# A hybrid decoder layer on eight cores: token projections by batch of 32, and a second batch's recurrent products placed behind the first output product

## The edit

Logits, `yb` and `ya` are computed for each batch of 32 tokens in four column groups, so that batch b stands in columns 256 b to 256 b + 255 of each bank. Batch 1's `ya` products are no longer done with batch 0's: product 0 stands behind the transposes of the recurrent half, product 1 behind the first output product, and 2 to 7 behind the collection of batch 0's statistics; only these release the ring's buffers. The pool half of the merge is scaled, transposed and copied for itself, batch 0's between the recurrences of chunks 5 and 6, and added to the recurrent half in one VectorE operation. Batch 1's output product has one tile between query transposes and scores and seven behind the scores. On ScalarE the decays and tanhs of chunks 4, 6 and 7 are put between copies of gate units; on VectorE the squares of the decays come as early as they can (those of chunks 6 and 7 into spare chunks of `X`), and the masks are built later.

```diff
-OUT_ORDER = (0, 1, 4, 5, 2, 3, 6, 7)
+OUT_ORDER = tuple(range(8))
...
+            def batch_tile(kind, k, b, out, stationary, start, stop):
+
+                tile = ring[:, ring_slot((kind, k)), :]
+                for g in range(GROUPS):
+                    last = mm(out[g * BATCH:(g + 1) * BATCH, :], stationary[:, b * BATCH:(b + 1) * BATCH],
+                              tile[:, g * GC:(g + 1) * GC], start=start, stop=stop)
+                return last
+
+            def batches_product(kind, k, bank, stationary, total):
+                pe.wait_ge(*ring_full((kind, k)))
+                for b in range(2):
+                    last = batch_tile(kind, k, b, ps[:, bank, b * GC:(b + 1) * GC], stationary,
+                                      k == 0 and b == 0, k == total - 1 and b == 1)
+                last.then_inc(used, 1)
+
             def logits_of(fill):
                 for kind, k in logits(fill):
-                    own_product(kind, range(k, k + 1), GLA_BANK if kind == "gla" else GLB_BANK, own_rows, C)
+                    batches_product(kind, k, GLA_BANK if kind == "gla" else GLB_BANK, own_rows(k), C)
...
-            own_product("yb", range(POOL_GROUPS), YB_BANK, lambda g: mixt[:, g, :], POOL_GROUPS)
-
-            pe.wait_ge(alpha_ready, 1)
-            pe.wait_ge(ri_evac, 4 * C)
-            for b in range(2):
+            for g in range(POOL_GROUPS):
+                batches_product("yb", g, YB_BANK, mixt[:, g, :], POOL_GROUPS)
+
+            def input_residual(b):
                 for k in QUERY_ORDER:
                     mm(ps[k // 2 * BATCH:(k // 2 + 1) * BATCH, O_BANK[b], k % 2 * P:(k % 2 + 1) * P],
                        own_rows(k)[:, b * BATCH:(b + 1) * BATCH], alpha_ident[:, :], start=k % 2 == 0, stop=False)
 
-            def merged_out(j):
-                return ps[:, MGT_BANK[j // 2], j % 2 * P:(j % 2 + 1) * P]
+            def ya_tile(c, b):
+                pe.wait_ge(*ring_full(("ya", c)))
+                return batch_tile("ya", c, b, ps[:, YA_BANK, b * GC:(b + 1) * GC], yat[:, c, :], c == 0, c == C - 1)
+
+            def half_transposed(bank, source, b):
+
+                for j in range(2):
+                    at = b * GC + j * P
+                    last = nc.tensor.transpose(ps[:, bank, at:at + P], source[:, at:at + P], ident[:, :])
+                return last
+
+            pe.wait_ge(alpha_ready, 1)
+            pe.wait_ge(ri_evac, 4 * C)
+            input_residual(0)
+            def second_batch(c):
+                ya_tile(c, 1).then_inc(used, 1)
 
             for c in range(C):
+                if c == C - 2:
+                    pe.wait_ge(thb_ready, 1)
+                    half_transposed(PMGT_BANK, thb, 0).then_inc(pool_done, 1)
                 pe.wait_ge(ya_ready, c + 1)
-                own_product("ya", range(c, c + 1), YA_BANK, lambda k: yat[:, k, :], C)
-            pe.wait_ge(thb_ready, 1)
-            for j in range(HD // P):
-                mm(merged_out(j), thb[:, j * P:(j + 1) * P], ident[:, :], start=j % 2 == 0, stop=False)
-            for b in range(2):
-                pe.wait_ge(mrg_ready, b + 1)
-                for j in (2 * b, 2 * b + 1):
-                    last = mm(merged_out(j), tha[:, j * P:(j + 1) * P], ident[:, :], start=False, stop=j % 2 == 1)
-                last.then_inc(mgt_done, 1)
-
-            def chunk_of(t):
-
-                def rows(k):
-                    at = (k % 4) * P + (k // 4) * OWN
-                    return t[:, at:at + OWN]
-                return rows
-
-            pe.wait_ge(mgt_act, 1)
+                last = ya_tile(c, 0)
+            last.then_inc(ya_done, 1)
+            input_residual(1)
+            pe.wait_ge(mrg_ready, 1)
+            half_transposed(MGT_BANK[0], tha, 0).then_inc(mgt_done, 1)
+            second_batch(0)
+
+            def merged_rows(b, k):
+                at = b * GC + k % 2 * P + k // 2 * BATCH
+                return mgt[:, at:at + BATCH]
+
             pe.wait_ge(wo_in, 16 * C)
-            merged_rows = chunk_of(mgt)
 
             def grouped(bank, stationary, moving, start, stop):
 
                 return last
 
             def output_product(b, ks):
+                pe.wait_ge(mgt_ready, b + 1)
                 for k in ks:
-                    if b == 0 and k == 2:
-                        pe.wait_ge(mgt_dve, 1)
-                    last = grouped(O_BANK[b], merged_rows(k)[:, b * BATCH:(b + 1) * BATCH], wo[:, k, :], False,
-                                   k == OUT_ORDER[-1])
+                    last = grouped(O_BANK[b], merged_rows(b, k), wo[:, k, :], False, k == OUT_ORDER[-1])
...
             output_product(0, OUT_ORDER).then_inc(o_done, 1)
-            output_product(1, OUT_ORDER[0:1])
-            pe.wait_ge(mask_ready, GROUPS + 1)
+            pe.wait_ge(thb_ready, 2)
+            half_transposed(PMGT_BANK, thb, 1).then_inc(pool_done, 1)
+            second_batch(1)
+            pe.wait_ge(same_ready, 1)
             collected(0)
-            output_product(1, OUT_ORDER[1:4])
+            for c in range(2, C):
+                second_batch(c)
             normal_transposes(0)
             query_product(0, 0)
-            output_product(1, OUT_ORDER[4:5])
+            pe.wait_ge(mrg_ready, 2)
+            half_transposed(MGT_BANK[1], tha, 1).then_inc(mgt_done, 1)
             query_transposes(0)
-            output_product(1, OUT_ORDER[5:6])
+            output_product(1, OUT_ORDER[0:1])
             scores(0)
-            output_product(1, OUT_ORDER[6:8]).then_inc(o_done, 1)
+            output_product(1, OUT_ORDER[1:8]).then_inc(o_done, 1)
...
+            pe.wait_ge(mask_ready, GROUPS)
...
+            gates_out(2, (0,))
             weight_high(11)
-            gates_out(2, range(3))
+            gates_out(2, (1,))
+            decayed(4)
+            gates_out(2, (2,), (0,))
             xc_high(7)
+            gates_out(2, (2,), (1,))
+            decay_tanh(4)
             gates_out(2, (3,))
-            decay(4)
             decay(5)
 
-            gates_out(3, (0, 1))
+            gates_out(3, (0,))
             decayed(6)
-            gates_out(3, (2,))
+            gates_out(3, (1,))
+            decayed(7)
+            gates_out(3, (2,), (0,))
             decay_tanh(6)
+            gates_out(3, (2,), (1,))
+            decay_tanh(7)
             gates_out(3, (3,))
-            decay(7)
             for c in range(4, C):
                 multiplier(c)
+            act.wait_ge(*multiplied("glb"))
+            act.wait_ge(ya_ready, 3)
+            S_.activation(thb[:, :], ps[:, GLB_BANK, :], ACT.Tanh, scale=0.5).then_inc(th_ready, 1)
             act.wait_ge(*multiplied("gla"))
-            act.wait_ge(ya_ready, 3)
             S_.activation(tha[:, :], ps[:, GLA_BANK, :], ACT.Tanh, scale=0.5).then_inc(th_ready, 1)
-            act.wait_ge(*multiplied("glb"))
-            S_.activation(thb[:, :], ps[:, GLB_BANK, :], ACT.Tanh, scale=0.5).then_inc(th_ready, 1)
-            act.wait_ge(mgt_done, 1)
-            S_.activation(mgt[:, 0:QUARTERS], ps[:, MGT_BANK[0], 0:QUARTERS], ACT.Copy, scale=0.5).then_inc(mgt_act, 1)
+
+            def pool_half_kept(b):
+                cols = slice(b * GC, (b + 1) * GC)
+                act.wait_ge(pool_done, b + 1)
+                S_.activation(thb[:, cols], ps[:, PMGT_BANK, cols], ACT.Copy, scale=0.5).then_inc(pool_kept, 1)
+
+            pool_half_kept(0)
+            ch.done(S_.activation(lam[:, 11, 1:2], lam[:, 11, 0:1], ACT.Sqrt))
...
             deviation_of(0)
+            pool_half_kept(1)
             even_chunks(0)
...
+            def square_of(c):
+                return X[:, SQUARE_CHUNK[c], :] if c in SQUARE_CHUNK else RT[:, c % 4, :]
+
+            def decay_square(c):
+
+                dve.wait_ge(a_done, c + 1)
+                if c not in SQUARE_CHUNK:
+                    dve.wait_ge(th_done, c + 1)
+                ch.done(V.tensor_tensor(square_of(c), A[:, c % 4, :], A[:, c % 4, :], ALU.mult))
+
             def squared_multiplier(c):
 
                 if c in SQUARED:
-                    dve.wait_ge(a_done, c + 1)
                     dve.wait_ge(th_done, c + 1)
-                    ch.done(V.tensor_tensor(RT[:, c % 4, :], A[:, c % 4, :], A[:, c % 4, :], ALU.mult))
                     ch.wait()
                 else:
                     dve.wait_ge(a2_done, c + 1)
                 starts = A[:, c % 4, 0:N].rearrange("p (m t) -> p m t", t=OWN)[:, 1:1 + RESETS, 0:1]
                 ch.done(V.tensor_tensor(starts, starts, cut.unsqueeze(2), ALU.mult))
-                V.scalar_tensor_tensor(M[:, c % 4, :], RT[:, c % 4, :], 1.0, M[:, c % 4, :], ALU.add, ALU.mult)\
+                V.scalar_tensor_tensor(M[:, c % 4, :], square_of(c), 1.0, M[:, c % 4, :], ALU.add, ALU.mult)\
...
             for c in (4, 5):
                 gated_input(c)
-            for c in (4, 5):
+                decay_square(c)
                 squared_multiplier(c)
             for c in (6, 7):
+                decay_square(c)
```

(67 more changed lines are left out.)

## The computation

```python
xr, gate_r, xp, g_logits = split(h @ w_in)                  # 1024, 1024, 512, 2048 wide
y_a = rglru_branch(xr, gate_r, ...) @ w_proj_a              # conv, gates, recurrence over time, GeLU gate
y_b = pool_branch(xp, ...) @ w_proj_b                       # trailing means over 2, 4, 8, 16 tokens
gates = sigmoid(g_logits)
merged = gates[..., :1024] * y_a + gates[..., 1024:] * y_b
h = layer_norm(ALPHA * h + merged @ w_out, ln1_g, ln1_b)

q = (h @ w_q).reshape(N, 8, 2, 128)                         # PEER: product-key retrieval
s = einsum("nhpd,hpkd->nhpk", q, sub_keys)                  # 2 x 128 scores for each of 8 heads
# the 16 best of each half, then of their sums: ids and softmax weights, 128 a token
u, v = expert_u[ids], expert_v[ids]                         # of 16384 experts, 1024 wide each
ffn = sum over ids of wts * gelu(u . h) * v
out = layer_norm(ALPHA * h + ffn, ln2_g, ln2_b)[meta tokens dropped]
```

## The kernel as it stood

| | before |
|---|---|
| time, median of 3 runs (lowest, highest) | 364.65 us (362.7, 379.31) |
| profiled execution: its time, span of the slowest core | 363.04 us, 361.2 us |
| span of the eight cores | 358.1 to 361.2 us |
| TensorE matmuls busy | 237.4 us (66%) |
| VectorE busy | 244.5 us (68%) |
| ScalarE busy | 129.2 us (36%) |
| GpSimd busy | 85.2 us (24%) |
| DMA | 111.23 MB, mean 308 GB/s |
| chain that ended last | DMA 38%, PE 29%, DVE 16%, issue 7%, POOL 4%, ACT 4% |

### Profiler output for the unedited kernel

One profiled execution on the slowest core, in us unless ns is written; L12 is line 12 of the kernel. 1 busy time (PEld: TensorE's weight loads), 2 busy tenths in 40 slices (PEclk: granted clock), 3 DMA queues, 4 the chain that ended last, 5 costly groups with the idle time before them and its releaser, 6 DMA issues.

```text
span 361.2 us, 5380 instructions; the slowest of 8 cores (358.1 to 361.2 us)
## 1 busy us (share of the span) xinstructions
PE 237.4 (66%) x2002; PEld 142.1 (39%) x2002; DVE 244.5 (68%) x613; ACT 129.2 (36%) x275; POOL 85.2 (24%) x95
## 2 busy tenths in 40 slices
PE   5699999999999999755265666085332253333763
PEld 5476799895997354341021121032010010000431
DVE  2879979597787952958994445975567964444453
ACT  3888338868769712233210100311131200000001
POOL 0000000000041300533245324056332183333400
PEclk9899999999999999965567555569555555555599
DMA  7999999999999998599999999999999999999991
GB/s 181 321 317 314 316 333 326 317 327 285 285 273 308 329 320 285 181 280 322 340 328 337 331 338 339 339 324 334 331 336 337 311 336 335 342 339 334 342 301 40
DMA packets 22491, 111.23 MB, mean 308 GB/s; under 512 B 3088, under 2 KB 3504, under 8 KB 14400
## 3 DMA queue, kind: packets, MB, share of 16 engines
q0 software_dynamic: 10928, 72.37, 60.6%
q1 hardware_dynamic: 11296, 38.37, 33.4%
q10 hardware_dynamic: 240, 0.13, 0.1%
HBM read 110.61 MB, written 0.26 MB: 307 GB/s over the span
## 4 chain that ended last, share of the span: by engine, by line
DMA 38%; PE 29%; DVE 16%; issue 7%; POOL 4%; ACT 4%; SPq 0%; POOLq 0%; DVEq 0%
DMA uv<-uv_d,idx 32%; PE ps L465 6%; PE ps L467 5%; PE ps L466 5%; PE ps L472 5%; PE ps L673 5%; DMA uv<-uv_d,last_idx 4%; POOL uv L449 3%; DMA htok<-xs_d 2%; DVE M L1265 2%; PE ps L610 1%; DVE X L1263 1%; DVE si L1442 1%; ACT L940 1%; DVE eq L1401 1%
## 5 line engine op out<-in xcount | busy, mean ns | idle before, releaser
L673 PE MATMUL ps<-uv,diag 128*32 128x256 f32 x512 | 62.6, 578 | 106.4 <-DVE diag L1500 104.2
L1493 DVE CUSTOM_DVE_ANT_0 junk<-h1dup,uv 128x1024 f32<-128x1024 f32 x64 | 78.5, 1227 | 66.4 <-DMA uv<-uv_d,idx 61.1
L449 POOL DMA_INDIRECT uv<-uv_d,idx x62 | 71.5, 1154 | 138.6 <-PE ps L673 106.9
L673 PEld LDWEIGHTS ps<-uv,diag 128*32 128x32 f32 x512 | 12.6, 134 | 150.8 <-DVE diag L1500 145.9
L1079 ACT ACTIVATE gz<-z 128x1 f32<-128x1 f32 x64 | 12.6, 202 | 132.5 <-DVE z L1493 125.5
L465 PE MATMUL ps<-ht_hi,whi 128*128 128x272 f32 (+1 forms) x120 | 34.7, 289 | 0.1
L467 PE MATMUL ps<-ht_hi,wlo 128*128 128x272 f32 (+1 forms) x120 | 34.2, 285 | 0.0
L466 PE MATMUL ps<-ht_lo,whi 128*128 128x272 f32 (+1 forms) x120 | 34.1, 284 | 0.0
L420 POOL DMA_DIRECT2D wo<-wo_d x8 | 4.4, 578 | 101.9 <-PE ps L467 101.9
L465 PEld LDWEIGHTS ps<-ht_hi,whi 128*128 128x128 f32 x120 | 22.6, 188 | 2.7 <-issue 1.6
L466 PEld LDWEIGHTS ps<-ht_lo,whi 128*128 128x128 f32 x120 | 22.6, 188 | 0.0
(11 more groups left out here) (204 smaller groups left out, 411.5 us busy)
## 6 DMA issues: line engine op xcount, KB each, us to landing
ring<-wgl_d SPq DMA_DIRECT2D x16, 512.0 KB, 18.4
ring<-wq_d SPq DMA_DIRECT2D x16, 512.0 KB, 14.6
ring<-wrnn_d SPq DMA_DIRECT2D x12, 512.0 KB, 18.2
ring<-wgr_d SPq DMA_DIRECT2D x8, 512.0 KB, 15.8
ring<-wpa_d SPq DMA_DIRECT2D x8, 512.0 KB, 8.2
wo<-wo_d POOLq DMA_DIRECT2D x8, 512.0 KB, 11.0
ring<-wxp_d SPq DMA_DIRECT2D x4, 512.0 KB, 15.0
ring<-wpb_d SPq DMA_DIRECT2D x4, 512.0 KB, 18.2
```

The source lines that it names most:

```text
L449: G.indirect_dma_start(uv[j % BUFS][:, :], None, uv_d, bass.IndirectOffsetOnAxis(ap=idx[:, j:j + 1], axis=0))\
L673: last = mm(ps[g * BATCH:(g + 1) * BATCH, bank, 0:GC], stationary, moving[:, g * GC:(g + 1) * GC], start=start, stop=stop)
L1493: V.tensor_tensor_reduce(junk[:, :], h1dup[:, j // BATCH_SLOTS, :], uv[j % BUFS][:, 0:D], 1.0, 0.0, ALU.mult, ALU.add, z[:, j:j + 1]).then ...
```

## Timing with the edit

Run time went up by 1.3%.

| | before | changed |
|---|---|---|
| time, median (lowest, highest) | 364.85 us (362.7, 379.31), 4 runs | 369.12 us (368.33, 381.4), 4 runs |
| ratio to before, 95% interval | | 1.013 [1.007, 1.019] |
| profiled execution: its time, span | 363.04 us, 361.2 us | 368.33 us, 366.5 us |
| spans of cores 0 to 3 | 360.5, 360.1, 359.3, 358.1 | 364.8, 362.6, 366.5, 364.8 |
| spans of cores 4 to 7 | 360.8, 361.2, 359.4, 361.2 | 364.2, 362.2, 361.6, 360.8 |

The kernel is 1.3% slower. In some executions the cores of one die show a lower granted clock and take longer, which gives the highest times of the table, and on the chip of the first four experiments it was mostly cores 0 to 3.

The account below looks back on a forecast made before the run. Expert-row gathers keep the DMA engines busy 0.99 from 160 to 352 us, so the end follows the first indices. Terms: -0.4 - 0.9 + 1.3 + 0.1 = +0.1 us; predicted 363.9 us, range 361.5 to 366.3.

Parts of the forecast that it names:

- the five tiles more of the output product ahead of the second query product: After the first scores: 2.3 us more delays the second query product, but 10 to 20 us of queued gathers cover it.
- Six tiles instead of three between the collection of the statistics and the norm's transposes: On TensorE: six second-batch tiles take 2.7 us against 1.43 of filler, and the norm's transposes wait behind them, +1.3 us.
- Merge in 2.2 instead of 3.1 us: From the last recurrent product to the first output product: some 2.2 us instead of 3.1, so -0.9 us.
- Pool half between recurrences: On VectorE's chain ahead of the merge: the pool half done between recurrences puts back about 0.4 us.
- ScalarE's refilled waits: At the early gate units: filling ScalarE's waits with chunk 4's decay starts the square roots about 0.8 us sooner.
- The clock, taken as full in the sum: Merge and output product on TensorE: one-batch tiles priced at 0.46 us, with no clock loss there in the sum.
- The rival that was named: Ring slots held by deferred tiles delay last query weights, clock falls: about 368 us; slower by over 2% given 0.03.
- the end follows the first index one to one: From first indices to kernel end: the end moves by as much as the first indices move, nearly one to one.
- the price of a tile for one batch at the full clock: Output product and second-batch tiles on TensorE: 0.46 us for a one-batch tile, against 1.08.
- the stretch of 144 to 150 us taken as ahead of the first indices: Before the gathers: DMA engines busy only 0.34 from 144 to 150 us, said to be before the first indices exist.
- the rule drawn from the busy DMA engines: During the gathers, 160 to 352 us, DMA busy 0.99: work hidden beside the gathers costs nothing.

Follow-up runs that it names:

- the first four experiments: Changed kernel with five identity transposes ahead of the last two `ya` products (375.24 us); products 0 to 4 put back (370.49); second query product earlier (367.62); both moves (366.27).

## Afterwards

### Why the prediction was wrong

The change was forecast to do nothing (363.9 us, range 361.5 to 366.3). The forecast's sum was +0.1 us, which from the 364.65 us then known gives 364.75, and not the 363.9 put down. The kernel took 369.1 us on one chip and 369.9 on another, against 364.9 before: 4.3 to 5 us more. In the two profiles 2.0 us of it are first indices that come later, on all cores, and 3.0 us are lost behind them, on cores 0 to 3 alone. The second, larger loss the forecast had put at zero.

**Main cause: the second query product was moved into the first gathers, and TensorE stops there on one die.** The forecast said that the five tiles more of the output product ahead of the second query product cost nothing, since 10 to 20 us of queued gathers cover them. This step failed. In the changed kernel ScalarE had the second query product 3.0 us behind the issue of the second gather on cores 4 to 7, but 10.1 to 10.6 us behind on cores 0 to 3. There the first product with an expert row came 16.9 to 17.7 us behind the second gather, where it had been 10.6 to 10.8 before. The cover was real but not enough. Eight buffers hold 25 us of transfers (eight of 1.05 MB at 332 GB/s). VectorE started on them some 6 us later, counted from the second gather, and did not make up for it: on cores 0 to 3 the ninth gather, the first that needs a freed buffer, went from 164.2 to 164.8 us before to 172.1 to 174.4 us. VectorE has the second top 16 to do behind the sixth slot, 11.5 us of work (178.6 to 190.1 us on the slowest core, 170.1 to 181.6 on core 0 before). Changed it could not catch up after that, and around 190 us the DMA engines had no buffer to fill: a share of 0.74 and 265 GB/s in 190 to 200 us on the slowest core against 1.00 and 336 before. Over 160 to 345 us the DMA engines of cores 0 to 3 stood idle for 3.3 to 4.3 us, against 1.0 to 1.7 before.

The proof is the changed kernel with its third gather held until both query products were kept: it starts its gathers later, the second query product and its transposes are in time and the hole near 190 us is gone on all eight cores, and it took 367.24 us against 369.88 for the changed kernel on the same chip. So the main cause costs up to 2.6 us; cores 4 to 7, which had no stop, got 0.9 us shorter too, and why is open. Putting the second query product ahead of the seven tiles, with all gathers as they were, shortened the wait for the first expert product to 13.1 to 14.1 us and closed the hole too, and cores 0 to 3 then took no longer from the first index to the end than cores 4 to 7 (212.7 and 212.6 us), where with the tiles ahead they took 4 us more. So it is the late order of TensorE together with the stop that costs the time: before, with a stop on the other die, the DMA engines stood idle no longer there (1.0 to 1.9 us against 1.0 to 1.7) than on the first. Why TensorE stops is open (below).

**Second cause: first indices 2.0 us later (145.49 to 147.53 us, mean of eight cores).** Of this the forecast had 0.1. Point by point:

- *Six tiles instead of three between the collection of the statistics and the norm's transposes, +1.3 us.* Right: statistics to norm transposes went from 2.53 to 3.86 us. With products 0 to 4 put back beside the first batch's, and one tile left there, it was 2.55 again.
- *Merge in 2.2 instead of 3.1 us, -0.9.* Right where the clock stayed full: from the last recurrence output to the first output product 3.37 us before, 2.58 after, on cores 1 and 7. On the other six cores it was 3.35 to 3.62, no gain at all.
- *Pool half between recurrences, +0.4.* Right: recurrence 4 to the last recurrence output took 0.33 us more.
- *ScalarE's refilled waits, -0.8.* Mis-sized: the time from ScalarE's first copy of an input product to recurrence 4 fell from 94.2 to 93.9 us, 0.3, and as that first copy itself came 0.3 later, recurrence 4 started at 119.54 us before and at 119.56 changed, in the mean of eight cores. What else sets the time before the square roots was not tried.
- *The clock, taken as full in the sum.* Failed, and this is the term missing altogether. The second batch's products had kept TensorE busy between the recurrences: 9.70 of the 10 us from 120 to 130 us before, 7.08 after on the slowest core, with waits of about 1.5 us for each of the last two recurrence outputs. Before, no core showed a halved clock until about 152 us. Changed, six of eight cores fell from 2.4 to 1.2 GHz between 127.8 and 130.2 us, for 3.4 us or for 6.8 us, just at the merge and the output product: granted 0.57 in 130 to 134 us on core 2 and 0.50 on core 4, against 1.00 before.

By these the interval from the last recurrence output to the first index is 17.41 us before and, changed, 17.95 at the full clock (-0.8 + 1.3), about 19.0 with one short halving and 20.4 with the long one. So the schedule itself gives +0.54 here and +0.33 ahead of the last recurrence output, and the clock in the mean +1.15 more (mean 19.10 of the eight cores), together the 2.0. The kernel with products 0 to 4 put back between the recurrences had the full clock on cores 4 to 7 and took 16.63 or 16.64 us there, and so had the one that also moves the second query product forward, so that the late place of these five tiles is what costs both the 1.3 us and the clock. Filling the two waits with five identity products each did not prevent it: two of four cores were halved all the same. The Trainium skill, in "TensorE: Matmul & The Clock Gate", section "A second HAM failure mode: psum-queue depth-cycling", tells of a kernel whose short and frequent idles between groups of matmuls make the clock go to and fro between its two levels. The trace agrees in that the clock fell here without a long idle, behind waits of 1.49 and 1.53 us on core 4; they were two waits and no regular series. Had the forecast costed the merge and the output product at 1.2 GHz, that would have been the 1.1 us between a core that stayed full and one halved once.

**The rival that was named did not happen,** though its 368 us came near. In it deferred tiles keep the ring's slots, the last query weights come late, TensorE waits and its clock falls, and the query products take twice 3.7 us. The last query weights landed at 143.6 to 146.6 us (144.5 to 145.8 before), ahead of the second query product, the DMA engines stood still after that (share 0.01 in 146 to 150 us on core 2), and the first query product took 3.71 us as before. The clock fell elsewhere, 11 us or more ahead of the first query product, by the emptied waits and not by late weights.

**What held:** that the end follows the first index one to one (on cores 4 to 7, 3.2 us less from the last recurrence output to the first index gave spans 3.2 us shorter), and the price of a tile for one batch at the full clock (0.46 us each, six in 2.73; two logits tiles in a row, now for each batch, took 1.93 us and 1.94 before). One reading was loose: the stretch of 144 to 150 us taken as ahead of the first indices has the first of them in it, at 145.8 us on that core, which changes nothing in the sum. What failed was the rule drawn from the busy DMA engines, that work beside the gathers is free.

### What to carry to other kernels

Work put "behind" a DMA-bound stretch is free only as long as the buffers stay ahead: compare when the first buffer is freed, plus what the consumer must do besides, with the time that the buffers hold (25 us here, missed by a chain that began 6 us late). Work that fills the gaps between a slow producer's steps may look like load on a waiting engine, but here it also held TensorE's clock; before it is moved out, cost what stands next at 1.2 GHz. Do an engine's last latency-bound product before the first burst of large transfers, or hold the burst for it: 2.7 us of waiting there gave back 2.6 us at the end.

### What the runs showed of the hardware

TensorE stopped for about 6 us during the first gathers, on the four cores of one die only. In the changed kernel the semaphore of the second query product's last matmul came 5.5 to 6.2 us after that matmul's modelled end on cores 0 to 3, and without delay on cores 4 to 7, in both of its profiles, taken on two chips. The matmuls of that product were spread out as well, over 4.5 to 5.8 us on cores 0 to 3 against 3.6. The kernel before has the same stop, on the other die: on cores 4 to 7 its second query product was 1.2 to 1.4 us late and the second scores 3.8 to 6.2 us, hidden in part behind a wait for the norm. With the third gather held no copy of a query product or its transposes was late, and the second scores on cores 0 to 3 by 0.7 to 0.8 us. What it is stays open. The traces show the 16 KB instruction blocks of TensorE's queue that start to move at 147.6 to 151.6 us in the changed kernel landing in 0.9 to 1.4 us on both dies. This agrees with the Trainium skill, "Runtime: NRT & Kernel Launch", section "Instruction fetch mechanics", where each engine's sequencer fetches blocks ahead by a DMA queue of its own and mostly hidden. So a late fetch is not seen, but no run tried it alone, nor gathers of another size.

The halving was not decided by the program alone: of eight cores with the same instructions and the same waits, six lost the full clock near 130 us in one execution of the changed kernel and seven in another, and five with the third gather held, which leaves TensorE's instructions as they are.
